# Layer 0: three contraction tiles enter the first projection before the RMS roots, and the third output tile runs tile by tile

### What is the reference?

```python
def rmsnorm(x, g):
    xf = x.astype(jnp.float32)
    y = xf * lax.rsqrt(jnp.mean(xf * xf, axis=-1, keepdims=True) + EPS)
    return (y * g.astype(jnp.float32)).astype(x.dtype)
...
def modulate(x, cond, g, w_mod, b_mod):
    mod = jax.nn.silu(cond) @ w_mod + b_mod
    shift, scale, gate = jnp.split(mod[:, None, :], 3, axis=-1)
    return rmsnorm(x, g) * (1 + scale) + shift, gate
...
def project(x, cond, g, w_mod, b_mod, w_in):
    h, gate = modulate(x, cond, g, w_mod, b_mod)
    return split_proj(h @ w_in), gate
```

### Which lines change?

The DMA order puts modulation row 0 and x tile 0 first, then the first weights, x tiles 1 to 4, row 1, x tiles 5 to 7, and the other rows. Tiles 0 to 2 enter as u = x * scale, with no root and no shift; four extra columns of h carry the shift, so the product of the shift lands in four extra PSUM columns. When the roots are there, VectorE multiplies the six banks by the root in place, and the shift's product is added as a bias when the tiles are copied out. Tiles 3 to 7 enter as whole h: VectorE multiplies x by the root in place, ScalarE makes the high half and, in a second activation, the whole h, and VectorE subtracts. TensorE makes modulation rows two tiles ahead rather than three. The third output tile runs with its contraction tiles in the order 3 to 7, 0, 1, 2 over three banks at once, and h of tiles 0 to 2 is made anew for it and for all that follows. A semaphore of the last layer's end is also shared with another, and one of the saved x with both layers. The diff, cut to its core:

```diff
+EXTRA = 4
+U_TILES = 3
+MADE = [3, 4, 5, 6, 7, 0, 1, 2]
...
-        h_hi = sb("h_hi", [P, KT, T], F32R)
-        h_lo = sb("h_lo", [P, KT, T], F32R)
+        h_hi_all = sb("h_hi", [P, KT, EXTRA + T], F32R)
+        h_lo_all = sb("h_lo", [P, KT, EXTRA + T], F32R)
+        h_hi, h_lo = h_hi_all[:, :, EXTRA:], h_lo_all[:, :, EXTRA:]
+        shifts = sb("shifts", [P, 2, 2])
...
-        first_scaled = (slots[:, 9], slots[:, 10])
+        first_whole = (slots[:, 7], slots[:, 8], slots[:, 9])
...
+        PARTS = ([(slice(0, CH), 0)], [(slice(CH, DEC_SEQ), 0), (CTX, 1)])
+        PART_COLS = (slice(0, CH), slice(CH, T))
+        ROW_BANK, TURN_BANK, SUM_BANK = 6, 7, 7
+        ROOT_BANK = (6, 7, 6)
+        def first_bank(n, c):
+            return 3 * n + c
+        def first_tokens(n, c):
+            at = EXTRA if c == 0 else 0
+            return psum[:, first_bank(n, c), at:at + CH]
+        def made(k, i):
+            return len(PARTS) * (U_TILES + MADE.index(k)) + i + 1
+        def make_first_high(act, k, i):
+            at = MADE.index(k)
+            act.wait_ge(signals[0].scaled, at + 1)
+            act.wait_ge(u_scaled, k + 1)
+            if k == U_TILES - 1:
+                act.wait_ge(u_done, 2 * NCH)
+            elif k < U_TILES:
+                act.wait_ge(first_used, k + 1)
+            for cols, cnd in PARTS[i]:
+                nc.scalar.activation(h_hi[:, k, cols], xy[:, k, cols], ACT.Identity,
+                                            bias=mods[:, 0, k, cnd:cnd + 1], scale=mods[:, 0, KT + k, cnd:cnd + 1])
+            if at >= 3:
+                act.wait_ge(signals[0].h_lo_ready, made(MADE[at - 3], i))
+            for cols, cnd in PARTS[i]:
+                last = nc.scalar.activation(first_whole[at % 3][:, cols], xy[:, k, cols], ACT.Identity,
+                                            bias=mods[:, 0, k, cnd:cnd + 1], scale=mods[:, 0, KT + k, cnd:cnd + 1])
+            last.then_inc(signals[0].h_hi_ready, 1)
...
+            sp.dma_start(cond_sb, cond).then_inc(cond_in, 16)
+            load_rows(0)
+            sp.dma_start(ident[:, :], ident_c).then_inc(consts_in, 16)
+            load_first(0)
+            sp.dma_start(bmod_sb, b_mod).then_inc(consts_in, 16)
+            sp.dma_start(layer_g[:, :, :], norm_g).then_inc(consts_in, 16)
+            load_weights(sp, 0, 0)
+            load_weights(sp, 0, 1)
+            for k in range(1, 5):
+                load_first(k)
+            load_rows(1)
+            for k in range(5, KT):
+                load_first(k)
+            for k in range(2, KT):
+                load_rows(k)
+            sp.wait_ge(signals[0].lo_ready, 3)
+            load_weights(sp, 0, 2)
...
+            def u_high(k, i):
+                act.wait_ge(x_in[k], 16)
+                act.wait_ge(u_scaled, k + 1)
+                for cols, cnd in PARTS[i]:
+                    last = nc.scalar.activation(h_hi[:, k, cols], xy[:, k, cols], ACT.Identity,
+                                                scale=mods[:, 0, KT + k, cnd:cnd + 1])
                 last.then_inc(signals[0].h_hi_ready, 1)
...
             copy_row(0)
-            high_half(act, 0, 1)
+            high_half(act, 0, 0, (0,))
+            u_high(0, 0)
+            high_half(act, 0, 1, (0,))
+            u_high(0, 1)
+            for k in range(5):
+                square(k)
             copy_row(1)
+            u_high(1, 0)
+            u_high(1, 1)
+            high_half(act, 0, 0, (1,))
+            high_half(act, 0, 1, (1,))
+            for k in range(5, KT):
+                square(k)
             copy_row(2)
-            def copy_rstd(c):
-                act.wait_ge(pro_norm[1], 3 * (c + 1))
-                nc.scalar.copy(first_rstd[:, cols_of(c)], psum[:, RSTD_BANK + c, 0:CH]).then_inc(pro_copied, 1)
-            copy_rstd(0)
-            copy_rstd(1)
-            for k in range(KT):
-                for i in range(len(first_parts(k))):
-                    make_high(k, i)
-                    if k == 0 and i == 0:
-                        copy_rstd(2)
-                if k + AHEAD < KT:
-                    copy_row(k + AHEAD)
-                if k == KT - 2:
-                    act.wait_ge(pro_half, 1)
-                    high_half(act, 0, 2, (0,))
+            copy_roots(0)
+            u_high(2, 0)
+            copy_roots(1)
+            u_high(2, 1)
+            copy_roots(2)
+            copy_row(3)
+            make_h(3)
+            copy_row(4)
+            make_h(4)
+            copy_row(5)
+            make_h(5)
+            act.wait_ge(first_used, U_TILES)
+            high_half(act, 0, 2, (0,))
+            copy_row(6)
+            make_h(6)
+            copy_row(7)
+            make_h(7)
...
+            def project(k, c, n):
                 if c == 0 and k % 4 == 0:
-                    pe.wait_ge(s.lo_ready, k // 4 + 1)
-                if k == 0 or c != 1:
-                    pe.wait_ge(s.h_lo_ready, first_count(k, c if k == 0 else c // 2))
-                for n in range(2):
-                    if k == 0 and n == 1:
-                        pe.wait_ge(pro_copied, c + 1)
-                    if k % 4 == 0 and c == 0 and n == 1:
-                        pe.wait_ge(s.lo_ready, 2 + k // 4 + 1)
-                    for w, h in ((w_hi, h_hi), (w_hi, h_lo), (w_lo, h_hi)):
-                        last = nc.tensor.matmul(psum[:, 3 * n + c, 0:CH], w[:, n, k, :], h[:, k, cols_of(c)],
-                                                start=(k == 0 and w is w_hi and h is h_hi),
-                                                stop=(k == KT - 1 and w is w_lo), skip_group_check=True)
-                    if k == KT - 1:
-                        last.then_inc(s.chunk_done, 1)
-                    if (k, c, n) == (KT // 2 - 1, NCH - 1, 1):
-                        last.then_inc(pro_half, 1)
+                    pe.wait_ge(s.lo_ready, 2 * (k // 4) + n + 1)
+                if n == 0 and c < 2:
+                    if k < U_TILES:
+                        pe.wait_ge(s.h_lo_ready, len(PARTS) * k + c + 1)
+                    else:
+                        pe.wait_ge(s.h_lo_ready, made(k, c))
+                if k == U_TILES:
+                    pe.wait_ge(u_rowed, 2 * c + n + 1)
+                at = EXTRA if c == 0 and k < U_TILES else 0
+                cols = slice(EXTRA + c * CH - at, EXTRA + (c + 1) * CH)
+                start = EXTRA - at if c == 0 else 0
+                for w, h in ((w_hi, h_hi_all), (w_hi, h_lo_all), (w_lo, h_hi_all)):
+                    last = nc.tensor.matmul(psum[:, first_bank(n, c), start:start + at + CH], w[:, n, k, :], h[:, k, cols],
+                                            start=(k == 0 and w is w_hi and h is h_hi_all),
+                                            stop=(k in (U_TILES - 1, KT - 1) and w is w_lo), skip_group_check=True)
+                if k == U_TILES - 1:
+                    last.then_inc(u_done, 1)
+                elif k < U_TILES and (c, n) == (NCH - 1, 1):
+                    last.then_inc(first_used, 1)
+                elif (k, c, n) == (KT // 2 - 1, NCH - 1, 1):
+                    last.then_inc(first_used, 1)
+                if k == KT - 1:
...
+            project_all(0, range(NCH))
             make_rows(1)
             turn_row(1)
+            project_all(1, range(2))
+            for c in range(NCH):
+                sums(c)
+            project_all(1, range(2, NCH))
             make_rows(2)
+            pe.wait_ge(sums_read, 1)
+            turn_row(2)
             for c in range(NCH):
                 spread(c)
-            for k in range(KT):
-                project(k, 0)
-                if k + AHEAD < KT:
-                    make_rows(k + AHEAD)
-                project(k, 1)
+            project_all(2, range(1))
+            pe.wait_ge(pro_copied, NCH)
+            make_rows(3)
+            project_all(2, range(1, 2))
+            turn_row(3)
+            project_all(2, range(2, NCH))
+            make_rows(4)
+            turn_row(4)
+            for k in range(3, KT):
+                project_all(k, range(1))
+                if k + 2 < KT:
+                    make_rows(k + 2)
+                project_all(k, range(1, NCH))
                 if k + 2 < KT:
                     turn_row(k + 2)
...
+            def u_low(k, i):
+                dve.wait_ge(s.h_hi_ready, len(PARTS) * k + i + 1)
+                for cols, cnd in PARTS[i]:
+                    last = nc.vector.scalar_tensor_tensor(h_lo[:, k, cols], xy[:, k, cols],
+                                                          mods[:, 0, KT + k, cnd:cnd + 1], h_hi[:, k, cols],
+                                                          ALU.mult, ALU.subtract)
+                last.then_inc(s.h_lo_ready, 1)
...
+            def rows_of(c):
+                for n in range(2):
+                    dve.wait_ge(u_done, 2 * c + n + 1)
+                    if c == 0:
```

(180 more changed lines are left out.)

105 lines of the change are left out of this document (47 added, 58 removed).

### Where does the old version spend its time?

How to read it: one execution, slowest core, us unless ns; L and a number is a source line. 1 busy time by engine, 2 the same in 40 slices (tenths; PEclk the granted TensorE clock), 3 DMA queues, 4 the chain that set the end, 5 groups by cost and what they waited for, 6 DMA issues and landing times.

```text
span 1189.9 us, 20243 instructions
## 1 busy us (share of the span) xinstructions
PE 1155.8 (97%) x8116; PEld 1098.4 (92%) x8116; DVE 609.1 (51%) x1387; ACT 448.9 (38%) x1015; POOL 366.8 (31%) x284
## 2 busy tenths in 40 slices
PE   3989999999999999999999999999999999999997
PEld 2789999989999999999999999998999999999997
DVE  4746776764764533252484354676334452324246
ACT  4433455444453111142354354544445311114233
POOL 1023331154352121223452233124434212222343
PEclk9999999999999999999999999999999999999999
DMA  8613132333310112224451111222211011222335
GB/s 344 219 57 110 60 113 70 107 103 99 118 61 19 36 53 89 91 92 159 143 198 51 64 48 37 79 98 67 65 55 54 27 45 36 89 93 80 103 114 178
DMA packets 42141, 110.79 MB, mean 93 GB/s; under 512 B 5953, under 2 KB 20417, under 8 KB 40769
## 3 DMA queue, kind: packets, MB, share of 16 engines
q1 hardware_dynamic: 38016, 105.58, 26.0%
q10 hardware_dynamic: 4032, 3.93, 0.9%
HBM read 99.27 MB, written 10.22 MB: 92 GB/s over the span
## 4 chain that ended last, share of the span: by engine, by line
PE 90%; DVE 1%; issue 0%; DVEq 0%; ACT 0%; ACTq 0%
PE psum L1141 72%; PE psum L1151 5%; PE psum L1170 5%; PE psum L1159 5%; PE psum L1178 1%; PE psum L1187 1%; PE psum L1196 0%; PE psum L1288 0%; DVE xy L1458 0%; PE psum L186 0%; DVE prob L1617 0%; PE psum L1204 0%; DVE xy L1743 0%; PE psum L1279 0%; PE psum L1280 0%
## 5 line engine op out<-in xcount | busy, mean ns | idle before, releaser
L291 POOL TENSOR_TENSOR w_lo<-w_raw,w_hi 128x512 fp32r<-128x512 f32 x144 | 203.4, 1434 | 640.7 <-ACT w_hi L285 636.3
L1141 PE MATMUL psum<-h_hi,w_hi 128*128 128x384 f32 x1680 | 350.8, 343 | 0.5 <-ACT w_hi L285 0.5
L1141 PE MATMUL psum<-h_lo,w_hi 128*128 128x384 f32 x1680 | 350.1, 340 | 0.0
L1141 PE MATMUL psum<-h_hi,w_lo 128*128 128x384 f32 x1680 | 326.7, 335 | 0.0
L1141 PEld LDWEIGHTS psum<-h_hi,w_hi 128*128 128x128 f32 x1680 | 286.7, 188 | 13.6 <-issue 9.4
L1141 PEld LDWEIGHTS psum<-h_hi,w_lo 128*128 128x128 f32 x1680 | 294.7, 188 | 0.0
L1141 PEld LDWEIGHTS psum<-h_lo,w_hi 128*128 128x128 f32 x1680 | 290.1, 188 | 4.1 <-issue 4.0
L285 ACT CAST w_hi<-w_raw 128x512 fp32r<-128x512 f32 x144 | 81.9, 618 | 163.0 <-PE psum L1141 144.1
L1025 ACT ACTIVATE prob<-prob,stat 128x512 f32<-128x512 f32 (+2 forms) x144 | 96.4, 671 | 85.5 <-DVE stat L1617 85.3
L1458 DVE SCALAR_TENSOR_TENSOR xy<-xy,silu 128x1024 f32<-128x1024 f32 x56 | 83.9, 1539 | 3.0 <-DMA xy<-in_w_mod 1.6
L1032 ACT COPY prob<-psum 128x512 f32<-128x512 f32 (+1 forms) x144 | 75.2, 544 | 27.1 <-PE psum L1159 26.6
(11 more groups left out here) (122 smaller groups left out, 1078.8 us busy)
## 6 DMA issues: line engine op xcount, KB each, us to landing
w_raw<-in_w_tiles SPq DMA_DIRECT2D x72, 512.0 KB, 3.3
xy<-in_w_mod SPq DMA_DIRECT2D x32, 512.0 KB, 4.4
table<-in_rpb SPq DMA_DIRECT2D x48, 192.0 KB, 3.5
slots<-in_w_mod SPq DMA_DIRECT2D x8, 1024.0 KB, 6.4
table<-in_w_tiles SPq DMA_DIRECT2D x16, 512.0 KB, 3.5
xy<-in_xT SPq DMA_DIRECT2D x8, 576.0 KB, 7.8
slots<-in_xT SPq DMA_DIRECT2D x8, 384.0 KB, 4.8
x_kept<-xy SPq DMA_DIRECT2D x8, 384.0 KB, 5.3
```

Source lines behind the costliest of these rows:

```text
L291: nc.gpsimd.tensor_tensor(w_lo[:, w % 2, a:b], RAW[raw_at(w)][:, a:b], w_hi[:, w % 2, a:b], ALU.subtract).then_inc(s.lo_ready, 1)
L1141: return nc.tensor.matmul(psum[:, bank, 0:CH], a[:, w % 2, k, :], h[:, k, cols], start=(turn == 0 and k == order[0]), stop=(turn == 2 and ...
```

### What were the times without the change?

| what | value |
|---|---|
| median of the kernel | 1190.68 us |
| the profiled execution | 1191.98 us, span 1189.9 us |
| PE busy | 1155.8 us (97%) |
| VectorE (DVE), ScalarE (ACT), GpSimd (POOL) busy | 609.1, 448.9, 366.8 us |
| PE in the chain that ended last | 90% |
| first projection product / third output tile's first product | 35.07 / 74.16 us |

### What was expected?

It took the first 88 us as bound by waits for h, not TensorE's work. The third output tile would end 6.6 us earlier, less 0.4 for new waits, giving 1184.5 us, range 1178.5 to 1190.0.

### What happened to the run time?

New time over old: 1.0139, so slower.

The changed kernel took 1207.34 us (median of 4 runs, 1207.07 to 1208.14) against 1191.16 us for the kernel before in the same set of runs. The ratio is 1.0139, with a 95% interval of 1.0126 to 1.0151: it is slower by 1.4%, and the forecast of 1184.5 us missed by 22.8 us. The profiled execution took 1207.32 us, with a span of 1205.5 us.

A forecast was written before the change was run, and what follows sets the result against it.

The forecast's parts named there:

- The stage is bound by the making of h: First 88 us: TensorE's work does not hold the kernel; while projecting, each contraction tile waits for its h.
- The roots: Start of layer 0: squares end near 29 us instead of 20, roots copied near 35, first rooted h whole near 44.
- the 6 us: Chain behind the squares: from their end near 29 us to the roots copied near 35.
- The beat of tiles 3 to 7 and the remaking: 5 us a tile, fifth h ready near 65; three h remade at 3.3 us each, last low half near 79.
- The end of the third tile: Third output tile: last products 2.5 us after the last low half, ending near 81.5 us instead of 88.1.
- The 0.4 us taken off for new waits: Behind the third output tile: new waits in rope and the first two tiles' copies take 0.4 of the 6.6 us won.
- The rival: Roots come 8 us later as VectorE's ordered work delays them; the serial chain shifts the time to 1193 us; slower 0.08.

The follow-up runs named there:

- four repairs: Changed kernel with 1152-word h rows, third tile's modulation rows early, whole h on VectorE, fourth tile's weights split before the copies: 1193.68 us, ratio 1.0024.

### Why was the prediction wrong?

The forecast was 1184.5 us, by a third output tile that ends at 81.5 us instead of 88.1, with all but 0.4 us of that carried to the end. The measured time was 1207.3 us, 16 us slower than the kernel before. The main cause is that the third output tile ended late, not early: at 96.96 us in the profile, 8.9 us after the kernel before. A wait for the first scores then cost 2 us, and the longer rows of h cost 4.3 us over the rest of the kernel. Together that is 15.2 of the 15.6 us by which the span grew. With these causes repaired together, the same idea took 1189.1 us, level with the kernel before (ratio 0.9992, 0.9984 to 1.0001); its third tile ended at 84.6 us, 3.5 us earlier than before, where the forecast had 6.6.

**What held.** The stage is bound by the making of h and not by TensorE's work, and what happens there can reach the end whole: with the third tile's modulation rows made ahead of the sums, the profile ran 4.1 us earlier at 104 us and 4.2 us earlier at the end. It does not always: with idle products that keep TensorE's clock up it ran 4.6 us earlier at 104 us and 1.4 at the end, since TensorE then waited longer for the first scores. The range failed because the links of one serial chain were put too short one after the other, and the rest of the kernel was taken as untouched.

**The roots (8.5 of the 15.5 us by which the third tile missed its forecast).** The forecast had the squares done near 29 us, the roots copied near 35 and the first rooted h whole near 44. Measured were 31.5, 44.2 and 52.5. So the squares were 2.5 us late, and the chain behind them, sums, roots, spreading and copies, took 12.8 us instead of 6; the last link was 0.8 us shorter than forecast. The wrong step is the 6 us, for which the forecast named no row: in the kernel before the same chain had taken 14.7 us, with 4.0 us for the sums and 3.2 for the spreading. In the change the sums took 4.0 us and the spreading 3.9, at a granted clock of 0.50 (1.2 GHz) behind early products with gaps between them, and TensorE spread the roots only at 39.6 us, behind a tile's modulation rows, though VectorE had them at 37.0. Both parts can be shortened, but neither was in the change. With 32 idle products in the gaps the clock stayed at 1.00, the sums took 2.07 us, the spreading 2.40, and the roots' first copy came 4.7 us earlier. With the modulation rows moved ahead of the sums it came 3.9 us earlier.

**The beat of tiles 3 to 7 and the remaking (3.7 us).** From the first whole rooted h to the last remade low half the forecast had 35 us, and 38.7 were measured. The step had the right mechanism: ScalarE's two activations, the low half and the next modulation stand in a row. It had the wrong size: 5 us a tile, with 3.3 us on ScalarE, and 3.3 us for a remade tile. Measured were 5.3 to 6.3 us a tile, with 3.7 on ScalarE, and 3.6 for a remade tile. The 3.3 us were taken from activations with a bias alone, while the change's have a bias and a scale. An activation of 384 columns with a bias alone took 0.62 us in the kernel before; with a bias and a scale it takes 0.71. The Trainium skill, page "ScalarE: Activation LUTs", section "What ACT_TABLE_LOAD costs", gives about 93 ns for each such operand, and the trace agrees: 90 ns, paid in each of the six activations of a tile. With the whole h made by VectorE the third tile ended at 88.8 us, 8.2 us earlier, which shows that ScalarE's second activation held the beat up.

**The end of the third tile (3.3 us).** The forecast allowed 2.5 us from the last low half to the end. It took 5.8: TensorE stopped for 2.56 us in the middle, for copies of the second output tile that ScalarE makes only after the remaking, and then ran products at 0.32 us instead of 0.17. With the copies first TensorE still stopped, for 2.55 us and now for a low half, but less was left to do behind it: the tile ended 2.5 us after the last low half, at 94.4 us, 2.6 us earlier. That repair alone brought nothing (1207.8 us): the wait for the first scores grew from 2.47 to 3.34 us, and products at half clock followed it.

**What was not foreseen behind the tile.** The 0.4 us taken off for new waits were 2 us: VectorE, late with its last low half, ran rotation and three multiplications for later modulation rows ahead of the first scores, and TensorE waited 2.5 us for them. With two of these multiplications put behind the scores, TensorE no longer stopped there, and how far the changed kernel stood behind the one before did not rise between 104 and 137 us (7.6 to 7.0 us, where it had risen from 9.2 to 11.3); the same edit in the kernel before changed nothing (ratio 1.0004).

**What the diff showed and the forecast passed over.** Four columns were put ahead of the tokens of h. With that alone, the kernel before took 1197.2 us against 1191.0 (ratio 1.0049, 1.0032 to 1.0066). With rows of 1152 words put back in the change, the distance behind the kernel before no longer grew after 137 us (12.6 us there, 12.4 at the end, where it had gone from 11.3 to 15.6); that run leaves out one product of the shift, and with four repairs and every product kept the distance did not grow either (3.0 to 3.2 us). The forecast treated the layout as free.

**The rival.** The strongest way to the other side was priced at 1193 us, for roots that come 8 us later than read. They came 9 us late, so the way was the right one. Its price was short by the beat, the stall, the wait for the first scores and the layout.

Why longer rows slow the products is not settled. A start 64 bytes further for all of h costs nothing, rows of 1156 and of 1168 words both cost, and no other length was tried.

### What carries over to other kernels?

Work that is begun early is worth only what the last link gains: list the chain through every engine's fixed order, and ask what each engine does while the early work is scattered, its clock included. When an engine is given a second pass to relieve another, price the pass with its own operands, and look at whether it stands in series with the step that it feeds. Change the row length of an operand that every later product reads only with a run of that alone, and compare the time from the start of one product to the next, since busy time hides the loss. When a forecast puts a chain at a new length, hold that length against what the same chain took in the trace before: here 6 us against 14.7.

### What did the runs show of the hardware?

- With all 60 us busy at a granted clock of 1.00, products of 384 columns started every 173.4 ns where their operand had rows of 1152 words, nearly all 173 or 174 ns apart. With rows of 1156 words they started every 175.1 ns (the kernel before with longer rows alone) and 175.6 (the change), and with 1168 words every 175.8, unevenly (168 to 182 ns). Over the kernel that is 4 to 7 us.
- The clock was granted at 0.50 from 25 to 40 us, where TensorE did products and small transposes with gaps between them. With idle products in two gaps of 2.2 us it was 1.00 from 20 to 40 us. Behind a wait of 3.34 us near 121 us it fell to 0.50; behind one of 2.47 us at the same place it stayed at 1.00. The length of one wait does not settle it: it was 0.50 from 70.2 to 73.4 us in the kernel before, behind a wait of 1.92 us, and from 92 to 97 us in the change, behind one of 2.56 us.
